# Attention stage: the probability-times-v products of one head spread over the first steps of the next, ahead of the transpositions of probabilities, and the past keys transposed first

## The edit

TensorE's order in a step becomes: scores, one transposition of the next head's raw data, products with v, and last the transpositions of probabilities (they stood ahead of the products). Part 1 of the products with v is no longer begun in step 7: its key blocks 0-1, 2-3 and 4-7 come in steps 0, 1 and 2 of the next head, and part 2 in step 3 (was step 1). Part 0 stays in step 5, now ahead of that step's transpositions of probabilities. The past keys are transposed first, in step 0 (were last, in step 6), and the pieces of k and v move back by a step; ScalarE's copies out of `prep` and VectorE's low part of the past keys move with them, the latter from step 7 to step 0, and the first transposition of k, now in step 1, waits for it. GpSimd's wait for part 2 of the products stood ahead of all its work for the next head; now it stands ahead of the past v alone. The loads of past keys and values are issued earlier in the order of the queue.

```diff
--- before.py
+++ after.py
@@ -1851,6 +1851,15 @@
                     sp.wait_ge(q_lo_done, h)
                 sp.dma_start(q_raw[:], zT[bass.ds(h * P, P)]).then_inc(q_loaded, 16)
                 if not first:
+                    sp.wait_ge(kc_turned, h)
+                    sp.wait_ge(vc_hi_done, h)
+                    sp.wait_ge(vc_lo_done, h)
+                    settle(sp, G["passed"])
+                sp.dma_start(kc_raw[:], k_cache[:, :, bass.ds(h, 1)].rearrange("p i h c -> p i (h c)")) \
+                    .then_inc(c_loaded, 16)
+                sp.dma_start(vc_raw[:], v_cache[:, :, bass.ds(h, 1)].rearrange("p i h c -> p i (h c)")) \
+                    .then_inc(c_loaded, 16)
+                if not first:
                     sp.wait_ge(biased[0], (h - 1) * 4)
                     sp.wait_ge(biased[1], (h - 1) * 4)
                 sp.dma_start(negc[b][:], d["negc"][bass.ds(h, 1)].to_broadcast([P, T_PROMPT + NS])) \
@@ -1860,15 +1869,6 @@
                 sp.dma_start(v_raw[:], zT[bass.ds(h * P + 2 * D_ATT, P)]).then_inc(v_loaded, 16)
                 if not first:
                     store_rows("v", v_tok, v_copied, v_stored, h - 1)
-                if not first:
-                    sp.wait_ge(kc_turned, h)
-                    sp.wait_ge(vc_hi_done, h)
-                    sp.wait_ge(vc_lo_done, h)
-                    settle(sp, G["passed"])
-                sp.dma_start(kc_raw[:], k_cache[:, :, bass.ds(h, 1)].rearrange("p i h c -> p i (h c)")) \
-                    .then_inc(c_loaded, 16)
-                sp.dma_start(vc_raw[:], v_cache[:, :, bass.ds(h, 1)].rearrange("p i h c -> p i (h c)")) \
-                    .then_inc(c_loaded, 16)
                 if not first:
                     sp.wait_ge(gated, (h - 1) * 3)
                 sp.dma_start(gate[b][:], zT[bass.ds(h * P + 3 * D_ATT, P)]).then_inc(gate_loaded[b], 16)
@@ -1912,12 +1912,14 @@
             def sub(out, a, hi, done):
                 nc.gpsimd.tensor_tensor(out, a, hi.bitcast(F32), ALU.subtract).then_inc(done, 1)
 
-            def prepare(h, b):
+            def prepare(h, b, first=False):
 
                 pool.wait_ge(k_hi_done, h + 1)
                 sub(k_lo[b][:], k_raw[:], k_hi[b][:], k_lo_done)
                 pool.wait_ge(q_hi_done, h + 1)
                 sub(q_lo[b][:], q_raw[:], q_hi[b][:], q_lo_done)
+                if not first:
+                    pool.wait_ge(weighed[2], h - 1)
                 pool.wait_ge(c_loaded, h * 32 + 32)
                 settle(pool, G["passed"])
                 nc.gpsimd.tensor_copy(vc_hi[b][:], vc_raw[:]).then_inc(vc_hi_done, 1)
@@ -1929,14 +1931,11 @@
                 pool.wait_ge(v_hi_done, h + 1)
                 sub(v_lo[b][:], v_tok[:], v_hi[b][:], v_lo_done)
 
-            prepare(0, 0)
+            prepare(0, 0, True)
 
             def head(h, b, i, first=False, last=False):
-                if not first:
-
-                    pool.wait_ge(weighed[2], h)
                 if not last:
-                    prepare(h + 1, 1 - b)
+                    prepare(h + 1, 1 - b, first)
             heads(pool, head)
 
         @block.tensor
@@ -1947,12 +1946,15 @@
                     mm = pe.matmul(out, lhs[x], rhs[y], start=(start and n == 0), stop=(stop and n == 2))
                 return mm
 
+            TURNS = (6, 0, 1, 2, 3, 4, 5)
+            FILL = (range(0, 2), range(2, 4), range(4, 8))
+
             def turn(h, m):
 
                 if m < 6:
                     src, loaded, done = (k_raw, k_loaded, k_turned) if m < 3 else (v_raw, v_loaded, v_turned)
                     if m == 0:
-                        pe.wait_ge(kc_lo_done, h)
+                        pe.wait_ge(kc_lo_done, h + 1)
                     elif m <= 3:
                         pe.wait_ge(k_copied, h * 3 + m)
                     else:
@@ -1964,7 +1966,7 @@
                         tr = pe.transpose(prep[0:rows, q * P:(q + 1) * P], src[:, t * P:t * P + rows], ident[:])
                     tr.then_inc(done, 1)
                 else:
-                    pe.wait_ge(v_copied, h * 3 + 3)
+                    pe.wait_ge(v_copied, h * 3)
                     pe.wait_ge(c_loaded, h * 32 + 32)
                     for q in range(NB):
                         tr = pe.transpose(prep[:, q * P:(q + 1) * P], kc_raw[:, q], ident[:])
@@ -2019,9 +2021,9 @@
                     tr.then_inc(p_turned[gi % 2], 1)
                 pe.nop().then_inc(prob_free[b], 1)
 
-            def weigh(h, x, hb, half=None):
-
-                if half != 1:
+            def weigh(h, x, hb, js=None):
+
+                if js is None or js[0] == 0:
                     gi = first_group[(3, 7, 8)[x]] - 1
                     for q in (gi - 1, gi):
                         pe.wait_ge(lo_done[q % 2], h * (per_head // 2) + (q // 2 + 1))
@@ -2029,7 +2031,7 @@
                 if x == 0:
                     pe.wait_ge(v_lo_done, h + 1)
                 if x < 2:
-                    for j in range(4 * x + 4) if half is None else range(4 * half, 4 * half + 4):
+                    for j in js or range(4 * x + 4):
                         lo = max(0, j - 4 * x) * P
                         mm = three(att[:, lo:512], 0, j == 0, j == 4 * x + 3,
                                    [v[hb][:, j] for v in (v_hi, v_lo)], [p[x][:, j, lo:512] for p in (pt_hi, pt_lo)])
@@ -2040,11 +2042,11 @@
                     mm = three(att[:, 0:T_SAMPLE], 0, False, True,
                                [v[hb][0:T_SAMPLE, TT] for v in (v_hi, v_lo)],
                                [p[x][0:T_SAMPLE, NB] for p in (pt_hi, pt_lo)])
-                if half != 0:
+                if js is None or js[-1] == 7:
                     mm.then_inc(weighed[x], 1)
 
             pe.wait_ge(masks_ready, 1)
-            for m in range(7):
+            for m in TURNS:
                 turn(0, m)
             scores(0, 0, 0, 0, 0)
             scores(0, 1, 0, 1, 0)
@@ -2056,18 +2058,16 @@
                     elif not last:
                         scores(h + 1, s % 2, h * 4 + (s // 2 + 1), s - 6, 1 - hb)
                     if s < 7 and not last:
-                        turn(h + 1, s)
-                    turn_probs(h, s)
-                    if s == 0 and not first:
-                        weigh(h - 1, 1, 1 - hb, 1)
-                    if s == 1 and not first:
+                        turn(h + 1, TURNS[s])
+                    if s < 3 and not first:
+                        weigh(h - 1, 1, 1 - hb, FILL[s])
+                    if s == 3 and not first:
                         weigh(h - 1, 2, 1 - hb)
                     if s == 5:
                         weigh(h, 0, hb)
-                    if s == 7:
-                        weigh(h, 1, hb, 0)
+                    turn_probs(h, s)
             heads(pe, head)
-            weigh(HEADS - 1, 1, 1, 1)
+            weigh(HEADS - 1, 1, 1)
             weigh(HEADS - 1, 2, 1)
 
         @block.scalar
@@ -2126,11 +2126,11 @@
 
             split_qk(0, 0, 0, True)
             split_qk(0, 0, 1, True)
+            split_kc(0, 0)
             for m in range(3):
                 copy_k(0, m)
             for m in range(3):
                 copy_v(0, m)
-            split_kc(0, 0)
             exponentials(0, 0)
 
             def head(h, hb, i, first=False, last=False):
@@ -2144,12 +2144,12 @@
                         continue
                     if s < 2:
                         split_qk(h + 1, 1 - hb, s)
-                    if s < 3:
-                        copy_k(h + 1, s)
-                    elif s < 6:
-                        copy_v(h + 1, s - 3)
-                    if s == 6:
+                    if s == 0:
                         split_kc(h + 1, 1 - hb)
+                    elif s < 4:
+                        copy_k(h + 1, s - 1)
+                    elif s < 7:
+                        copy_v(h + 1, s - 4)
             heads(act, head)
 
         @block.vector
@@ -2221,11 +2221,11 @@
                         low_parts(h, s - 1)
                     elif not first:
                         low_parts(h - 1, 7)
-                    if s == 1 and not first:
+                    if s == 3 and not first:
                         gate_out(h - 1, 1, 1 - hb)
-                    if s == 2 and not first:
+                    if s == 4 and not first:
                         gate_out(h - 1, 2, 1 - hb)
-                    if not last and s == 7:
+                    if not last and s == 0:
                         low_kc(h + 1, 1 - hb)
                     if s == 6:
                         gate_out(h, 0, hb, i)
```

## What the kernel has to compute

```python
def _fox_block(q, cq, qpos, k, v, ck_t, kpos):
    s = jnp.einsum('bthd,bshd->bhts', q, k, preferred_element_type=jnp.float32) * (HEAD_DIM ** -0.5)
    bias = jnp.transpose(cq.astype(jnp.float32), (0, 2, 1))[..., :, None] - ck_t[:, :, None, :]
    mask = kpos[None, :] <= qpos[:, None]
    s = jnp.where(mask, s + bias, NEG_INF)
    pr = jax.nn.softmax(s, axis=-1)
    return jnp.einsum('bhts,bshd->bthd', pr.astype(v.dtype), v)
```

## Baseline

| | |
|---|---|
| median of 3 runs | 2473.47 us (2468.51 to 2474.2) |
| profiled execution, its time and span | 2475.24 us, 2473.5 us |
| attention stage in the trace | about 1232 to 1462 us |
| one head, as a stretch of the trace | 28.45 us (1289.55 to 1318.00) |
| busy in that head | PE 24.96 us, DVE 21.30 us, ACT 16.03 us, POOL 10.72 us |
| granted TensorE clock in it, and over the whole span | 0.88 and 0.968 of full speed |

### Its profile

The page is one execution under the profiler, slowest core; times in us unless marked ns, Lnnn a source line. Parts: engine busy times, 40 slices in busy tenths (PEclk is TensorE's granted clock), DMA queues, the critical chain, the costliest instruction groups (busy, mean ns, idle before and its releaser), DMA issues. The chain is left out here.

```text
span 2473.5 us, 43304 instructions
## 1 busy us (share of the span) xinstructions
PE 2272.9 (92%) x16025; PEld 2138.9 (86%) x16025; DVE 1593.3 (64%) x2934; ACT 781.4 (32%) x1651; POOL 317.3 (13%) x350
## 2 busy tenths in 40 slices
PE   3989999999899999999688877888999999999996
PEld 3989999999899999999577757886888888999996
DVE  6768766776777878884377754755445666334664
ACT  6442333333433333333465534321001113001112
POOL 0011000000112112111233314200001110001110
PEclk9999999999999999999799888998999999999998
DMA  7474444444767788774455524435445446434332
GB/s 236 143 241 113 133 130 129 146 136 136 263 196 213 216 229 229 218 222 128 167 167 172 163 68 181 149 124 175 119 114 164 121 112 200 115 107 130 107 104 97
DMA packets 399412, 390.28 MB, mean 158 GB/s; under 512 B 73896, under 2 KB 341704, under 8 KB 392800
## 3 DMA queue, kind: packets, MB, share of 16 engines
q1 hardware_dynamic: 354176, 271.50, 38.1%
q0 software_dynamic: 20704, 77.95, 9.6%
q10 hardware_dynamic: 24384, 38.87, 4.9%
HBM read 257.56 MB, written 122.01 MB: 153 GB/s over the span
## 5 line engine op out<-in xcount | busy, mean ns | idle before, releaser
L745 PE MATMUL acc<-t_act,w_hi 128*128 128x264 f32 x5376 | 889.3, 288 | 20.0 <-DVE zb L1321 8.0
L745 PEld LDWEIGHTS acc<-t_act,w_hi 128*128 128x128 f32 x5376 | 749.8, 189 | 27.2 <-issue 25.7
L745 PE MATMUL acc<-t_act,w_lo 128*128 128x264 f32 x2688 | 549.0, 286 | 0.0
L2608 PE MATMUL post_acc<-region_hi,w_post_hi 128*128 128x272 f32 (+1 forms) x1536 | 419.0, 327 | 23.7 <-DVE region_lo L2717 19.0
L745 PEld LDWEIGHTS acc<-t_act,w_lo 128*128 128x128 f32 x2688 | 418.0, 189 | 0.0
L2608 PE MATMUL post_acc<-region_hi,w_post_lo 128*128 128x272 f32 (+1 forms) x1536 | 416.1, 325 | 0.0
L2608 PE MATMUL post_acc<-region_lo,w_post_hi 128*128 128x272 f32 (+1 forms) x1536 | 415.4, 325 | 0.0
L1296 DVE TENSOR_TENSOR w_lo<-w_raw_f,w_hi 128x512 fp32r<-128x512 f32 x288 | 198.0, 687 | 164.4 <-ACT w_hi L953 164.2
L2608 PEld LDWEIGHTS post_acc<-region_hi,w_post_hi 128*128 128x128 f32 x1536 | 258.6, 189 | 49.8 <-issue 16.2
L2608 PEld LDWEIGHTS post_acc<-region_lo,w_post_hi 128*128 128x128 f32 x1536 | 259.0, 190 | 22.2
L2608 PEld LDWEIGHTS post_acc<-region_hi,w_post_lo 128*128 128x128 f32 x1536 | 257.5, 190 | 22.8
(11 more groups left out here) (381 smaller groups left out, 3249.1 us busy)
## 6 DMA issues: line engine op xcount, KB each, us to landing
w_raw_f<-in_w_in_dram SPq DMA_DIRECT2D x96, 512.0 KB, 4.0
w_raw<-in_w_out_dram SPq DMA_DIRECT2D x64, 512.0 KB, 4.7
w_raw<-in_w_pg_dram SPq DMA_DIRECT2D x64, 512.0 KB, 4.7
cT<-zb SPq DMA_DIRECT2D x24, 1056.0 KB, 4.3
zb<-cT POOLq DMA_DIRECT2D x96, 264.0 KB, 5.9
zT<-zb POOLq DMA_DIRECT2D x80, 264.0 KB, 3.5
eT<-e_out ACTq DMA_DIRECT2D x16, 528.0 KB, 3.0
t_act<-tS POOLq DMA_DIRECT2D x7, 1056.0 KB, 10.4
```

What stands on the lines that cost most here:

```text
L745: mm = pe.matmul(out[:, c, 0:QN], w[:, k, :], t_act[:, SIDE[r], x, k, c * QN:(c + 1) * QN], start=(opens and k == 0 and m == 0), stop=(k = ...
L2608: mm = pe.matmul(acc[b][:, c, 0:width], w[:, k, :], a[region][:, k, start:start + width], start=(k == 0 and n == 0), stop=(k == KD - 1 and ...
```

## Expected

TensorE was taken to bound the kernel where the change acts, busy 24.96 us of a 28.45 us head. Savings of 11 and 3 us against additions of 13, 6 and 3 gave +8 us: 2480 us, range 2463 to 2491.

## On the chip

Run time went up by 0.97%.

| | kernel before | changed kernel |
|---|---|---|
| median, on the same chip | 2468.51 us (2466.35 to 2474.2, 5 runs) | 2493.85 us (2482.7 to 2498.07, 5 runs) |
| ratio to before | | 1.0097, 95% interval 1.0073 to 1.0120 |
| profiled execution, its time and span | 2475.24 us, 2473.5 us | 2482.7 us, 2480.9 us |
| attention stage in the trace | 255.4 us | 275.2 us |
| of it, up to the first transposition of probabilities | 19.1 us | 23.3 us |

The kernel became slower by about 1%, 18 to 30 us by the interval. The profiled execution of the changed kernel is the shortest of its five. Outside the attention stage, where nothing was changed, it took 2480.9 - 275.2 = 2205.7 us against 2473.5 - 255.4 = 2218.1 us before, so the two spans differ by only 7.4 us. The two stages are therefore compared, and not the spans: 19.8 us more.

What follows compares the result with a forecast made beforehand.

Steps and rivals of the forecast that it cites:

- the likeliest case: Whole kernel: slower than before, chance 0.48, against 0.28 for faster and 0.24 for within 0.3%.
- the sum: Whole kernel: gaps removed (-11, -3 us) and waits added (+13, +6, +3 us) come to +8 us.
- the 1.81 us gap ahead of step 3: TensorE's largest gap, before step 3's transpositions of probabilities: should go in six heads, about -11 us.
- 11 and 3: Savings forecast: about 11 us from step 3's gap in six heads, 3 us from step 7 at 0.5 us a head.
- the transposition of k would wait: Step 1: wait for the past keys' low part, 1.7 to 1.9 us in seven heads, +13 us.
- The wait of step 2: Step 2: the next piece of k waits for ScalarE, about 0.9 us, +6 us.
- that for v in steps 5 and 6: Steps 5 and 6: less cover for copies of v and low parts of probabilities, about 0.5 us a head, +3 us.
- The clock: TensorE's clock: left as it was, since the new gap is as long as the old one.
- The other side of the forecast: Steps 1 and 2 gaps under 1 us, clock full, old gap and loss gone: about 2456 us; faster had chance 0.28.
- The 1.7 us a head: Behind the old gap: clock averaged 0.75 over 6.85 us, read as a loss of about 1.7 us a head.

## Afterwards

### Why the prediction was wrong

The main cause of the slowdown is a serial loop between TensorE and ScalarE through the one bank `prep`, made by putting the products with v ahead of the transpositions of probabilities. ScalarE takes the high part of the step's probabilities, and only behind it empties `prep`; TensorE may fill `prep` again after that, then makes its products, then transposes the next probabilities. With the products inside this loop they cover none of ScalarE's work. In the trace of the changed kernel TensorE waits 21.2 us in all until `prep` has been emptied, where it was 3.3 us. Two runs show the loop from both sides. With the transpositions of probabilities put ahead of the products again, and nothing else, these waits fell to 4.1 us and the kernel took 2476.52 us instead of 2493.85, the attention heads 233.5 us instead of 251.9. With TensorE's new order left, but ScalarE's copies put ahead of its high parts of probabilities, it took 2470.65 us, a ratio of 1.0006 (0.9982 to 1.0029) to the kernel before, and the heads took 229.3 us; none of these waits was left. One turn of the loop, between the transpositions of probabilities of steps 1 and 2, took 3.75 us there and 5.19 us in the changed kernel, with the same work in it.

Point by point:

- Direction: slower was the likeliest case (a chance of 0.48), and it came. The size failed: 2480 us was forecast, in a range to 2491, and the changed kernel took 2493.85 us against 2468.51 us for the kernel before on the same chip, +25 us (18 to 30), where the sum had been +8 us. (The forecast was made on three runs of the kernel before with a median of 2473.47 us, so it missed the difference by more than the two times alone show.)
- That the 1.81 us gap ahead of step 3 would go was right, and for the reason given: the normalization there took 1.35 us, where it had taken 2.75 beside GpSimd's low part of q. The waits for normalizations fell by 8.4 us (10.8 to 2.4) and those of transpositions for low parts of probabilities by 2.1; 11 and 3 had been credited. New waits for normalizations, of 0.45 to 0.85 us, came in steps 0 and 1. With the transpositions put ahead of the products again the gap of step 3 stayed away too, but waits for normalizations came to 12.6 us in all, in steps 0 and 1: it is the products standing ahead that keep them low.
- That the transposition of k would wait 1.7 to 1.9 us in step 1 for the past keys' low part, in seven heads, was right: 1.76 to 1.85 us, 12.6 us in all, with 13 forecast. This wait and the next two are the waits of the loop, which the prediction had as three separate gaps. The chain was k's high part 1.08, the past keys' 0.60 and the low part 0.69 us, as read before. The wait of step 2 came out smaller (0.33 to 0.91 us in six heads, 4.2 us for 6, and 2.3 us net, as 1.9 us of such waits in the first head went), that for v in steps 5 and 6 as forecast (3.0 us more, for 3).
- The step that failed is the sum, which put three waits at nothing without a reason. The terms it named came, together, to about +7 us for the +8 forecast: +12.6, +2.3 and +3.0 added, 8.4 and 2.1 taken away. The three that it left out measured 11.4 us in all. The start of the stage, where the first past keys must land and be split ahead of k, took 23.3 us instead of 19.1 (+4.2). The sample products wait in step 3 for VectorE to empty `att` after part 1 of the products (+4.3, from 0.9 to 5.2). They had followed part 1 in the next step before as well, but behind that step's transpositions of probabilities; with those ahead of the products again the wait was back at 0.9 us. The load of past values lands late for step 0 (+2.9): the past keys are wanted there six steps sooner, and the queue issues the load behind another that waits for the gating of the sample rows, which moved from step 2 to step 4; which of the two weighs more was not tested. TensorE needs only the past keys in step 0, but one counter counts both loads, and the values land last. TensorE's busy time grew by about 2 us over the stage as well, for a reason not found. With small waits of the kernel before that went (about 1 us), this makes the 19.8 us of the stage.
- The clock was left as it was, and that held: 0.93 in the heads before and after. The other side of the forecast, in which it would have stayed full throughout and given 2456 us, needed gaps under 1 us in steps 1 and 2, and that of step 1 was 1.76 to 1.85. The 1.7 us a head that the prediction put on the lower clock behind the old gap counts idle time too: of the 6.85 us TensorE was busy 5.04, so about 1.3 us is the better estimate from the same row.
- A lesson on how single waits add up: after the result, the 12.6 us of waiting for the past keys' low part looked like the cause, and it was not one by itself. With the past keys put back to the end of the head the kernel still took 2491.41 us: TensorE waited 13.4 us for copies of k (4.2 in the changed kernel), and the transpositions of step 7 waited 11.4 us more for low parts of probabilities. With that chain shortened by 1 us (ScalarE's high part of the past keys ahead of that of k), the kernel took 2494.99 us: the gap of 1.85 us became one of 0.87 and another of 0.87, the second for a normalization that took 2.27 instead of 0.80 us, as GpSimd's low part of k (2.45 us) had begun 0.4 us earlier; with GpSimd idle, in the kernel before, it took 0.42 us. The Trainium skill, in "SBUF — State Buffer", section "Who interferes with whom", says that VectorE and GpSimd share a pair of ports that the first to issue holds for its whole instruction, and names tensor_scalar among the operations that can need it; the trace agrees, as the normalization, a tensor_scalar, ends 0.2 us after GpSimd does. With past keys and values loaded first, the waits for that load went to zero, and the kernel took 2493.82 us.

### What to carry to other kernels

Before an engine's work is moved ahead as filling, follow the bank that it shares with another engine once around: work that stood between "handed over" and "needed again" covers the other engine, and the same work moved behind "needed again" becomes part of the loop. If the filling has to stay there, turn round the other engine's order, so that it empties the contended bank ahead of the work that waits for the next hand-over; here this alone took back 23 us. A sum of single gaps should also have a line for each resource that a moved operation enters or leaves (here the start of the stage, the accumulator bank, and the load queue).

### What the runs showed that had not been expected

- Shortening a single wait of 1.8 us in seven heads by half gained nothing, and neither did taking away all waits for a late load (2.9 us): in both runs other waits grew, and the heads stayed between 251.3 and 252.2 us, against 251.9 us.
- Spreading the products over more steps was not what cost time: spread, but behind the transpositions of probabilities again, the heads took 233.5 us, 2.8 us less than before the change. With ScalarE's order turned round instead they took 229.3 us, 7.1 us less than before, and 4.5 us of that were eaten by the start of the stage, which takes longer with the past keys first (23.6 us against 19.1).
- The overlap of a normalization on VectorE with a low part on GpSimd, which had made the old gap of 1.81 us in step 3, moved to another step with each of these changes of order. In the changed kernel it stood in step 0 (2.5 us instead of 0.55 in most heads), with the past keys put back to the end in step 7 (2.40 us, 0.50 in the changed kernel), with the past keys' high part taken first in steps 0 and 1 (2.27 us in step 1, 0.80 in the changed kernel). With ScalarE's order turned round it stood in step 2 (2.0 to 2.7 us instead of 0.49) and TensorE hardly waited for it: what such an overlap costs depends on what TensorE has to do meanwhile.
- Parts of the program that were not touched differed by 12.4 us between two single profiled executions (2205.7 and 2218.1 us outside the attention stage), half of the effect that was looked for. Of the seven profiled executions five lie between 2215.7 and 2220.2 us there, and two, the changed kernel and that with the past keys at the end, at 2205.7 and 2208.0. The stage in the trace told the cause sooner than the total.
